# Last layers: GpSimd's mask additions in pieces of two heads, the first weight differences moved from GpSimd to DVE, DVE's order in the last down chunks

### What does this kernel compute?

```python
def second_block(x, ...):                                # T = 256 tokens, D = 1024, D_FF = 2816
    for l in range(2):
        x = x + 0.5 * swiglu(rms_norm_2(x, ffn1_norm[l]), w_gate, w_up, w_down)
        h = rms_norm_2(x, mix_norm[l])
        ...                                              # projections, heads normed
        o_na = neighbourhood_attention(qa, ka, va, na_rpb[l])   # scores + bias, masked with -1e30, 8 heads
        o_sw = sliding_window_gqa(qs, ks_, vs, t5_bias, sw_sink[l])  # the same with another bias and mask, 8 heads
        ...                                              # gates, w_branch, w_out
        x = x + 0.5 * swiglu(rms_norm_2(x, ffn2_norm[l]), w_gate, w_up, w_down)

def swiglu(x, w_gate, w_up, w_down):
    return (silu(x @ w_gate) * (x @ w_up)) @ w_down
```

### Which lines change?

It has four parts.

- GpSimd's additions of the masks are cut into pieces of two heads (128x512 instead of 128x2048 elements), four to a token block, for both masks and both layers.
- In ffn1 of layer 0 the differences of weights of group 0 are made by DVE, interleaved with `blocks_summed` in the order S3, T3, S1, T1, S2, T2, T4. In the three other swiglus GpSimd still makes them.
- At the end of each swiglu DVE takes `quarter_hidden(0)` and `gained_next(0)` ahead of the additions of S1 T1, and `gained_next(1)` behind the addition of S4 B22 (`back`, 3).
- In group 0 of every swiglu TensorE takes the product with S4 ahead of the sums of squares, DVE makes S4 ahead of `squares_added`, and the sums of squares go into the bank of the transposes, so that group 1 needn't wait for ScalarE's root.

```diff
--- before.py
+++ after.py
@@ -1406,7 +1406,7 @@
             def turned(c):
 
                 pe.wait_ge(*V.at((tag, l, "hid", c)))
-                pe.wait_ge(*(A.at((tag, l, "hidden", c - 1)) if c else A.at((tag, l, "first", 0))))
+                pe.wait_ge(*(A.at((tag, l, "hidden", c - 1)) if c else A.at((tag, l, "root"))))
                 if (l, n, c) == (0, 1, 2):
                     pe.wait_ge(*A.at("distance"))
                 for j in range(2):
@@ -1423,7 +1423,7 @@
                     return lambda k: y.US[:, i, k, :]
 
                 def t(i):
-                    pe.wait_ge(*(V.at((tag, l, "t", c, i)) if c else S.pool.at((tag, l, "t", i))))
+                    pe.wait_ge(*(V.at((tag, l, "t", c, i)) if c or (l, n) == (0, 1) else S.pool.at((tag, l, "t", i))))
                     return tw[:, i]
 
                 if (l, n, c) == (0, 1, 3):
@@ -1432,7 +1432,8 @@
                 if c == 0:
                     first_group(gate, up, first, x, z, w, s, t)
                     return
-                pe.wait_ge(*(A.at((tag, l, "first", c - 1)) if c > 1 else A.at((tag, l, "root"))))
+                if c > 1:
+                    pe.wait_ge(*A.at((tag, l, "first", c - 1)))
                 product(first[:, 0:T], raw(0, 0), gate[:, 0:4]).then_inc(*done.up((tag, l, "first", c)))
                 if c >= 2:
                     pe.wait_ge(*V.at((tag, l, "x", c - 2)))
@@ -1481,13 +1482,13 @@
                 else:
                     last_tokens()
                 ins.then_inc(*done.up((tag, l, "x", 0)))
+                pe.wait_ge(*ring.landed(("up", l, n, 0)))
+                product(w[:, T:2 * T], s(3), up[:, 4:8]).then_inc(*ring.free(("up", l, n, 0), 2))
 
                 pe.wait_ge(*V.at((tag, l, "squares")))
                 for tt in range(TT):
-                    ins = mm(bank[FIRST_BANK][:, tt:tt + 1], squares[:, 0, P * tt:P * tt + P], ones[:, 0:1], True, True)
+                    ins = mm(bank[TURN_BANK][:, tt:tt + 1], squares[:, 0, P * tt:P * tt + P], ones[:, 0:1], True, True)
                 ins.then_inc(*done.up((tag, l, "sum")))
-                pe.wait_ge(*ring.landed(("up", l, n, 0)))
-                product(w[:, T:2 * T], s(3), up[:, 4:8]).then_inc(*ring.free(("up", l, n, 0), 2))
 
             groups = FB // 2
             for c in range(groups):
@@ -2067,7 +2068,7 @@
                 nc.scalar.copy(y.first, bank[first_bank(c)][:, 0:T]).then_inc(*done.up((tag, l, "first", c)))
                 if c == 0:
                     act.wait_ge(*TE.at((tag, l, "sum")))
-                    root((tag, l, "root"), y.rinv_t, bank[FIRST_BANK][:, 0:TT], 1.0 / D, MAIN)
+                    root((tag, l, "root"), y.rinv_t, bank[TURN_BANK][:, 0:TT], 1.0 / D, MAIN)
                 if (l, n, c) == (0, 1, 3):
                     act.wait_ge(*TE.at("distance"))
                     nc.scalar.copy(y.dist[0:SW_H, :], bank[TURN_BANK][0:SW_H, :]).then_inc(*done.up("distance"))
@@ -2701,13 +2702,15 @@
             tag = f"ffn{n}"
             groups = FB // 2
 
-            def weights_summed(c):
+            def weights_summed(c, which=range(4)):
                 gate, up, tw = ring.tile(("gate", l, n, c)), ring.tile(("up", l, n, c)), y.TW[c % 2]
                 dve.wait_ge(*ring.landed(("gate", l, n, c)))
                 dve.wait_ge(*ring.landed(("up", l, n, c)))
                 if c >= 2:
                     dve.wait_ge(*S.chunk.at(("up", l, n, c - 2)))
-                for i, (a, b) in enumerate(((up[:, 0:4], gate[:, 0:4]), (up[:, 4:8], tw[:, 0]), (up[:, 4:8], up[:, 0:4]), (gate[:, 4:8], tw[:, 1]))):
+                terms = ((up[:, 0:4], gate[:, 0:4]), (up[:, 4:8], tw[:, 0]), (up[:, 4:8], up[:, 0:4]), (gate[:, 4:8], tw[:, 1]))
+                for i in which:
+                    a, b = terms[i]
                     if i in (1, 3):
                         dve.wait_ge(*done.at((tag, l, "t", c, i // 2)))
                     v.tensor_tensor(tw[:, i], a, b, ALU.subtract).then_inc(*done.up((tag, l, "t", c, i)))
@@ -2748,11 +2751,18 @@
                     v.scalar_tensor_tensor(out=y.hid[:, t, :], in0=up, scalar=y.rinv_t[:, t:t + 1], in1=y.sg[:, t, :],
                                            op0=ALU.mult, op1=ALU.mult).then_inc(*done.up((tag, l, "hid", c) if t else None))
 
-            if not by_quarters(l, tag):
+            if (l, n) == (0, 1):
+
+                dve.wait_ge(*S.chunk.at(ring.last_freed(WEIGHT_SUMS[0])))
                 for i in (2, 0, 1):
                     blocks_summed(l, tag, i)
+                    weights_summed(0, (i,))
+                weights_summed(0, (3,))
+            elif not by_quarters(l, tag):
+                for i in (2, 0, 1):
+                    blocks_summed(l, tag, i)
+            blocks_summed(l, tag, 3)
             squares_added(tag, y.sq8 if (l, n) == (0, 1) else y.sq8_heads)
-            blocks_summed(l, tag, 3)
             first_sums(0)
             weights_summed(1)
             invert((tag, l, "root"), y.rinv_t, (tag, l, "inverse"))
@@ -2835,16 +2845,19 @@
             add(r[1], r[0], "S2 T2")
             add(r[0], r[0], "A12 B21", (tag, l, "back", 0))
             add(r[2], r[1], "S3 T3")
+            quarter_hidden(0)
+            gained_next(0)
             add(r[3], r[1], "S1 T1")
             add(r[1], r[2], "S1 T1", (tag, l, "back", 1))
-            quarter_hidden(0)
-            gained_next(0)
             add(r[2], r[2], "A22 T4", (tag, l, "back", 2))
             quarter_hidden(1)
+            quarter_hidden(2)
+            if n == 1:
+                gained_next(2)
+            add(r[3], r[3], "S4 B22", (tag, l, "back", 3))
             gained_next(1)
-            quarter_hidden(2)
-            gained_next(2)
-            add(r[3], r[3], "S4 B22", (tag, l, "back", 3))
+            if n == 2:
+                gained_next(2)
             if after == (1, "ffn1"):
                 for i in (2, 0, 1):
                     blocks_summed(1, "ffn1", i)
@@ -2983,11 +2996,7 @@
 
         tag = f"ffn{n}"
         gate, up, tw = ring.tile(("gate", l, n, 0)), ring.tile(("up", l, n, 0)), y.TW[0]
-        if (l, n) == (0, 1):
-
-            pool.wait_ge(*S.chunk.at(ring.last_freed(WEIGHT_SUMS[0])))
-        else:
-            pool.wait_ge(*S.chunk.at(("down",) + ((l, 1) if n == 2 else (l - 1, 2)) + (max(c for c, x in enumerate(DOWN_PLACE) if x < 2),)))
+        pool.wait_ge(*S.chunk.at(("down",) + ((l, 1) if n == 2 else (l - 1, 2)) + (max(c for c, x in enumerate(DOWN_PLACE) if x < 2),)))
         for name in ("gate", "up"):
             pool.wait_ge(*ring.landed((name, l, n, 0)))
         terms = ((up[:, 0:4], gate[:, 0:4]), (up[:, 4:8], tw[:, 0]), (up[:, 4:8], up[:, 0:4]), (gate[:, 4:8], tw[:, 1]))
@@ -3012,7 +3021,6 @@
     squares_added("moe0")
     squares_added("cd", CD_FIRST)
     squares_added("moe1")
-    weights_summed(0, 1)
 
     pool.wait_ge(*S.chunk.at(("expert", 1, NE - 1, 2, KB // 2 - 1)))
     late = [(flat(y.NA_MASK), 0, 512), (flat(y.sw_mask), 512, 1024), (y.hot, 1024, 1536)]
@@ -3028,16 +3036,21 @@
         nc.gpsimd.dma_start(y.SW_BIAS[:, :, t, :], pairs).then_inc(*I["sw_bias"].up(t))
     pool.wait_ge(*I["sw_bias"].at(TT - 1))
     for t in range(TT):
-        mask = y.sw_mask[:, t, :].rearrange("p (o k) -> p o k", o=1).broadcast_to([P, SW_H, T])
-        nc.gpsimd.tensor_tensor(y.SW_BIAS[:, :, t, :], y.SW_BIAS[:, :, t, :], mask, ALU.add).then_inc(*done.up(("sw_bias", t)))
+
+        for h in range(0, SW_H, 2):
+            mask = y.sw_mask[:, t, :].rearrange("p (o k) -> p o k", o=1).broadcast_to([P, 2, T])
+            part = y.SW_BIAS[:, h:h + 2, t, :]
+            nc.gpsimd.tensor_tensor(part, part, mask, ALU.add).then_inc(*done.up(("sw_bias", t) if h == SW_H - 2 else None))
     for l in range(LAYERS):
         if l:
             weights_summed(l, 1)
         pool.wait_ge(*I["na_bias"].at((l, ROWS - 1, ROWS - 1)))
         pool.wait_ge(*I["late"].at("all"))
         for t in range(TT):
-            mask = y.NA_MASK[:, t, :].rearrange("p (o k) -> p o k", o=1).broadcast_to([P, NA_H, T])
-            nc.gpsimd.tensor_tensor(y.NA_BIAS[:, :, t, :], y.NA_BIAS[:, :, t, :], mask, ALU.add).then_inc(*done.up(("na_bias", l, t)))
+            for h in range(0, NA_H, 2):
+                mask = y.NA_MASK[:, t, :].rearrange("p (o k) -> p o k", o=1).broadcast_to([P, 2, T])
+                part = y.NA_BIAS[:, h:h + 2, t, :]
+                nc.gpsimd.tensor_tensor(part, part, mask, ALU.add).then_inc(*done.up(("na_bias", l, t) if h == NA_H - 2 else None))
         weights_summed(l, 2)
 
 
```

### What does the profiler show before the change?

The page is one execution under the profiler, slowest core; times in us unless marked ns, Lnnn a source line. Parts: engine busy times, 40 slices in busy tenths (PEclk is TensorE's granted clock), DMA queues, the critical chain, the costliest instruction groups (busy, mean ns, idle before and its releaser), DMA issues.

```text
span 2660.0 us, 27212 instructions
## 1 busy us (share of the span) xinstructions
PE 2519.0 (95%) x11522; PEld 1547.1 (58%) x11522; DVE 1184.1 (45%) x1969; ACT 437.0 (16%) x877; POOL 95.6 (4%) x55
## 2 busy tenths in 40 slices
PE   9999999889999999987879999999999999999999
PEld 5344343424368833332338857888866875878884
DVE  4971221212165521110126755545656664653665
ACT  2111110001132210000011101531101111260110
POOL 0011000000000000000011100001001100001000
PEclk9999999999999999999999999999999999999999
DMA  9853999999961599999996553324444644323441
GB/s 370 326 221 128 407 428 425 428 427 428 425 263 64 221 371 428 425 429 426 428 422 197 172 190 136 118 75 193 175 174 158 190 174 155 130 100 138 161 184 67
DMA packets 90598, 690.06 MB, mean 259 GB/s; under 512 B 25316, under 2 KB 27748, under 8 KB 29164
## 3 DMA queue, kind: packets, MB, share of 16 engines
q1 hardware_dynamic: 87984, 682.66, 64.3%
q0 software_dynamic: 848, 2.90, 0.3%
q10 hardware_dynamic: 1644, 2.76, 0.3%
HBM read 687.22 MB, written 1.06 MB: 259 GB/s over the span
## 4 chain that ended last, share of the span: by engine, by line
PE 81%; DMA 13%; DVE 5%; issue 0%; ACT 0%; POOL 0%; SPq 0%; DVEq 0%; POOLq 0%
PE bank L766 79%; DMA ring<-in_stream 8%; DMA ring_high<-in_stream 3%; PE bank L769 2%; DMA ring_low<-in_stream 2%; DVE ab_z L2291 1%; DVE moe_turned L2483 1%; DVE moe_silu L2481 0%; DVE hidden L2788 0%; DVE normed L2660 0%; DVE normed L2667 0%; DVE gates L2820 0%; DVE hidden L2826 0%; DVE moe_results L2487 0%; DVE ring L2713 0%
## 5 line engine op out<-in xcount | busy, mean ns | idle before, releaser
L766 PE MATMUL bank<-normed,ring 128*128 128x256 f32 (+1 forms) x1824 | 493.7, 427 | 9.4 <-DVE normed L2667 5.5
L766 PEld LDWEIGHTS bank<-normed,ring 128*128 128x128 f32 x1824 | 341.7, 190 | 155.6 <-issue 106.6
L766 PE MATMUL bank<-ring,gates 128*128 128x256 f32 (+1 forms) x1504 | 378.3, 396 | 8.0 <-DVE gates L2676 8.0
L766 PE MATMUL bank<-ring,moe_chosen 128*64 128x512 f32 x1504 | 334.5, 595 | 29.8 <-DMA ring<-in_stream 29.7
L766 PEld LDWEIGHTS bank<-ring,gates 128*128 128x128 f32 x1504 | 284.2, 192 | 66.9 <-issue 23.0
L766 PE MATMUL bank<-ring,normed 128*128 128x256 f32 (+1 forms) x1376 | 313.8, 374 | 0.7 <-DVE cd_rinv L2534 0.5
L766 PEld LDWEIGHTS bank<-ring,normed 128*128 128x128 f32 x1376 | 256.1, 190 | 37.4 <-issue 2.3
L766 PEld LDWEIGHTS bank<-ring,moe_chosen 128*64 128x64 f32 x1504 | 105.4, 137 | 246.8 <-issue 190.8
L2481 DVE TENSOR_TENSOR moe_silu<-bank,moe_silu 128x512 f32<-128x512 f32 x32 | 22.1, 691 | 407.3 <-PE bank L766 407.3
L766 PE MATMUL bank<-ring,moe_turned 128*64 128x512 f32 (+1 forms) x832 | 165.1, 547 | 19.8 <-DVE moe_turned L2483 18.0
L766 PE MATMUL bank<-ring,ffn_hidden 128*128 128x512 f32 x352 | 170.6, 592 | 0.0
(11 more groups left out here) (403 smaller groups left out, 2440.8 us busy)
## 6 DMA issues: line engine op xcount, KB each, us to landing
ring<-in_stream SPq DMA_DIRECT2D x138, 2048.0 KB, 24.6
ring<-in_stream SPq DMA_DIRECT2D x264, 1024.0 KB, 5.8
ring_low<-in_stream SPq DMA_DIRECT2D x10, 2048.0 KB, 37.0
ring_high<-in_stream SPq DMA_DIRECT2D x10, 2048.0 KB, 37.8
ring_far<-in_stream SPq DMA_DIRECT2D x9, 2048.0 KB, 34.8
hidden<-in_stream SPq DMA_DIRECT2D x10, 1024.0 KB, 36.5
normed<-in_stream SPq DMA_DIRECT2D x10, 1024.0 KB, 39.2
ring_filter_freq<-in_stream SPq DMA_DIRECT2D x6, 1024.0 KB, 13.9
```

Of the source, the lines that this page charges most:

```text
L766: return nc.tensor.matmul(o, lhsT, rhs, start=start, stop=stop, skip_group_check=True)
```

### What were the times without the change?

| | before |
|---|---|
| time, median of 3 runs | 2659.36 us (2659.0 to 2660.95) |
| the profiled execution: time / span | 2661.32 / 2660.0 us |
| PE busy | 2519.0 us (95%) |
| DVE busy | 1184.1 us (45%) |
| ACT busy | 437.0 us (16%) |
| POOL (GpSimd) busy | 95.6 us (4%), 55 instructions |
| mean granted TensorE clock | 0.995 |
| chain that ended last | PE 81%, DMA 13%, DVE 5% |
| one weight difference 128x1024 on DVE (L2713) | 1.22 us |
| PE's waits from 1560 us to the end, by the waits view | 14.0 us in 13 waits, all for DVE |

### Did it help?

New time over old: 0.9977, so close to no change.

| | before | after |
|---|---|---|
| time, median of 20 runs | 2659.86 us (2656.97 to 2661.34) | 2653.57 us (2649.81 to 2656.73) |
| ratio to before | | 0.9977, 95% interval 0.9971 to 0.9984 |
| span of the profiled execution | 2660.0 us | 2650.8 us |
| PE busy | 2519.0 us | 2516.9 us |
| POOL busy, instructions | 95.6 us, 55 | 92.6 us, 69 |

The kernel is faster by 6.3 us, 0.23%; 13 us were forecast, and the time lies above the range. The rest is found by setting starts of the same matmul groups in the two traces against each other.

The account below looks back on a forecast made before the run. The prediction took TensorE to be busy in the last layers except for short waits on DVE. Terms of 4 us (first differences), 5 us (mask pieces) and 4 us (ends) summed to 13 us: 2646.5 us, range 2642.5 to 2651.5 us.

Parts of the forecast that it names:

- First weight differences: Start of ffn1, layer 0: with differences on DVE the first product starts about 4 us earlier; 4 us together.
- lateness of 0.8 us: Group 1 of layer 0's ffn1: the extra differences make DVE late again by about 0.8 us.
- slow stretch behind the wait: Eight matmuls behind layer 0's first ffn1 wait: 1.6 us slow, may be avoided by a shorter wait; 1 us counted.
- Mask additions in pieces: Sums of down blocks: DVE waits for one piece; 2 to 2.5 us per layer plus 0.5 us for slower clock: 5 us.
- alternation: At the mask's addition, DVE's four operations may alternate with four pieces; in the slower case, 2662 us, all waits stay.
- DVE's order at the ends: Quarter 0 goes into DVE's idle time: about 1.4 us per layer at ffn1's end, 0.7 us per ffn2 end; 4 us.
- The product ahead of the squares: Product moved ahead of the squares: hides nothing that is waited for now, so no gain was counted.

### Why was the prediction wrong?

The time fell by 6.3 us (2659.86 to 2653.57 us) and not by 13. The main cause of what was gained is the first weight differences: on DVE they no longer hold DVE's own multiplications by the gain, and with them alone put back on GpSimd the kernel took 2657.89 us, 4.3 us more. The rest is, by the traces, DVE's order at the end of the two ffn1. The main cause of what was missed is that cutting the mask additions into pieces gained nothing: with them alone made whole again the kernel took 2653.55 us, and TensorE's waits behind them came to 7.4 us in both kernels.

- **First weight differences, 4 us forecast, 4.1 us in the trace.** TensorE's wait for DVE at the start of layer 0's ffn1 fell from 6.96 to 2.78 us, which is the step as forecast. Two small terms beside it were off and cancelled, so that the sum of this part came out right in part by luck. The lateness of 0.8 us that was forecast for DVE in group 1 did not come: TensorE waits for nothing there. The slow stretch behind the wait, counted as 1 us to be had back, did not go: the first eight matmuls take 3.56 us as against 3.58 before, although the wait is 4.2 us shorter.

- **Mask additions in pieces, 5 us forecast, nothing measured.** This is the step that failed. The prediction counted 2 to 2.5 us in each layer because DVE would wait for one piece. It named alternation, and then did not carry it through. In group 7 of ffn1, where the mask is added, TensorE waits for a chain of six DVE operations, four sums of down blocks and behind them two hidden operations, one after the other in DVE's program. While one runs, the next piece of GpSimd is ready and goes in ahead of the next DVE operation, and a held sum takes 1.65 us for work of 0.69 us. One wait of 4.3 us became four of about 0.95 us in layer 0 (three sums and the second hidden operation) and five in layer 1 (all four sums and the second hidden operation). TensorE's wait went from 3.6 to 3.3 us in layer 0 and from 3.5 to 4.1 us in layer 1. With pieces of one head the sums started every 1.13 us in place of 1.67 and the waits fell to 1.9 and 1.7 us, which shows that it is one piece per operation. With pieces of two heads and the additions started one group later the waits vanished and the kernel took 2642.17 us. With whole blocks at that same later place it took 2645.35 us. So the contention was worth what the prediction hoped for and more; the pieces did not take it away, the place does.

- **DVE's order at the ends, 4 us forecast, 2.7 us in the traces.** DVE takes the first quarter of the result, and its gain, ahead of two additions. At the end of each ffn1 1.3 us came back, as forecast (1.4). At the end of ffn2, forecast at 0.7 us each, nothing did. In layer 0 the gain of quarter 0 was brought forward into the time of GpSimd's differences for the next ffn1; it took 1.92 us in place of 0.69, and TensorE waited 0.98 us for the transpose where it had waited 0.6 and 0.2:

```profile
2010.00 2.35 POOL L3007 TENSOR_TENSOR ring<-ring 128x1024 f32<-128x1024 f32 x1
...
2010.97 1.92 DVE L2668 TENSOR_TENSOR normed<-hidden,layer_vectors 128x512 f32<-128x512 f32 x1
...
2014.46 0.65 PE L769 MATMUL bank<-kept,gates 128*128 128x128 f32 x4 [0.98 <-DVE gates L2830]
```

In the last ffn2 TensorE waited 0.8 us in all before and waits 0.8 us after; the wait that was to come back wasn't there. That the order is worth 2.6 us rests on the traces, where the stretch from ffn1's down matmuls into the mixer took 82.1 us in each layer with the old order (two traces) and 80.8 us with the new one (six traces, with one exception of 81.14 us); with the order alone put back the kernel took 2654.59 us, 1.0 us more, and the interval of that time holds both 2.6 us and nothing.

- **The product ahead of the squares, nothing forecast.** It was not tried alone. In the one group where it can be set apart, from the product behind the first wait to the next transposes, it is 17.91 us after and 17.84 us before.

The Trainium skill, SBUF — State Buffer, section "SBUF: two separate sides", says that DVE and GpSimd share a pair of ports under an exclusive lock, held for the whole instruction, and that a DVE operation with two SBUF inputs contends only with a GpSimd operation that reads SBUF. The traces agree: the held sum of down blocks, all of it in SBUF, took 4.88 to 5.01 us beside a whole mask addition, and an addition that reads a PSUM bank took its usual 0.69 us beside one (here in the kernel before):

```profile
1482.50 0.69 DVE L2733 TENSOR_TENSOR gates<-bank,gates 128x512 f32<-128x512 f32 x1 [2.06 <-PE bank L766]
```

### What carries over to other kernels?

Where two engines shut each other out for whole instructions, count how many instructions of the critical chain meet the other engine's stream: cutting the other's work into pieces shortens one wait and makes one for each link of the chain. Moving the work to where the held engine has slack and few such operations takes the wait away: here 11.4 us for one added wait, against nothing for the cut alone. At the new place, where two operations in a row are held, the cut did help: two operations took 1.92 us with it and 5.96 us without. And before an operation is brought forward into idle time, look at what the other engine does in that time.

### What was not expected of the hardware?

GpSimd's pieces are slowed as well: eight pieces took 10.2 us beside a few held DVE operations (11.2 us in one of the traces), 11.6 us beside the sums and hidden operations of group 7 and 13.2 us beside weight differences, against 9.0 us for the two whole instructions.

A wait of TensorE costs more than itself, but not in each execution. In the five kernels where it waited 3.2 to 4.1 us in group 7 (before, after, and the three with one part of the change put back; ten places), the next group took its usual 12.09 us in three places and 13.26 to 14.46 us in seven. The chain that ended last has such pairs, here of the kernel after in layer 0 and 1 (start us, us):

```profile
1488.34 12.09 PE bank L766 x56
...
2116.81 13.78 PE bank L766 x56
```

The granted clock is what differs. Of the kernel after, by the windows view (stretch, length, busy time of each engine with its instructions, granted clock, DMA share, GB/s), from that group's start in layer 1:

```profile
2116.80:2120.80 4.00, 4.00 (x13) 3.22 (x12) 3.97 (x5) 0.59 (x1) 0.00 (x0) 0.58 0.00 0
2120.80:2124.80 4.00, 4.00 (x19) 3.52 (x19) 1.68 (x3) 0.51 (x1) 0.00 (x0) 1.00 0.02 4
```

The mean of 0.58 of full speed is a stretch mostly at the lower level, 1.2 GHz; 4 us later it is at 2.4 GHz again. In the kernel before it is the other way round: 0.57 behind the wait of 3.6 us in layer 0, where the next group took 13.78 us, and 1.00 behind the wait of 3.5 us in layer 1, where it took 12.09 us:

```profile
1495.40:1499.40 4.00, 4.00 (x12) 3.18 (x11) 3.97 (x5) 0.58 (x1) 0.00 (x0) 0.57 0.00 0
2126.40:2130.40 4.00, 4.00 (x20) 3.53 (x19) 3.97 (x5) 0.57 (x1) 0.00 (x0) 1.00 0.00 0
```

Behind waits of 1.7 to 1.9 us (four places, with pieces of one head and with whole blocks one group later) there was no such stretch. Behind the 2.8 us ahead of group 0's second product in layer 0 there was one in each of the six traces that have this wait. So in the traces of before and after the slow group lies in layer 0 in one and in layer 1 in the other. That is 1.7 of the 2.0 us less that the three groups about the mask's addition took in layer 0, and 1.7 of the 2.2 us more in layer 1; nothing shows it to be an effect of the change. It may also be part of why the kernel after ranges over 7 us in 20 runs and the one without these waits over 2.2 us in five; that was not measured.
